# Branch and GLU products in three passes over rounded parts, pad slots out of the gather, output matrix resident before its stage

### What is the reference?

```python
# hybrid_mixer
z = rms_norm(x) @ w_in                        # q, k, v, xr, gr, u and 3 x 1024 gate columns
o_attn = window_attention(q, k, v, sink)      # [512, 512]
o_lru  = gelu(gr) * (h_forward + h_backward)  # [512, 512]
zg     = gelu(y) @ w_glu + b_glu              # [512, 1024], y from the S5 scan
o_ssm  = zg[:, :512] * sigmoid(zg[:, 512:])
proj   = einsum('blkw,kwd->blkd', stack(o_attn, o_lru, o_ssm), w_branch)
x      = x + (sum_k proj_k * sigmoid(gates_k)) @ w_out
# hier_moe: group and expert chosen per token, two experts each
h = silu(xt @ w1[e]) * (xt @ w3[e]);  y += weight * (h @ w2[e])
```

### What does the change do?

The branch and GLU weights now come as 16 more slabs of the same pipeline as `w_in`: rounded by ScalarE, the low part by VectorE. `channels` makes three passes for each row block. The operands are split too: attention output by VectorE as it leaves PSUM, the LRU output in one step `L` ahead of `S` 3 (a ScalarE copy and a VectorE subtraction over 128 x 2048), the gelu output in steps `E`, the GLU output as it is made. The order of the jobs changes: a branch slab serves two products, so branches 1 and 0 run on uneven `d`. The output matrix gets 8 slots of its own in `r1` and is loaded during the GLU. Expert 0's w1 and w3 load at the end of the output product and its split follows the router's exponentials, the low part on VectorE. Unused slots hold row number 512, which the gather's bounds check drops; the gather's buffers are cleared once.

```diff
-    (2, 0): [("M", 2)], (2, 2): [("K", 3), ("Y", 2)], (2, 3): [("Z", 2), ("M", 3)],
-    (2, 5): [("Y", 3)], (2, 6): [("Z", 3)],
+    (2, 0): [("M", 2), ("E", 0)], (2, 1): [("E", 1)], (2, 2): [("K", 3), ("Y", 2)], (2, 3): [("Z", 2), ("M", 3)],
+    (2, 4): [("E", 2)], (2, 5): [("Y", 3)], (2, 6): [("Z", 3), ("E", 3)],
...
-         ("P", ("q", 1)), ("S", 2), ("P", ("q", 2)), ("W", 3), ("P", ("q", 3)), ("S", 3), ("A", 0),
+         ("P", ("q", 1)), ("S", 2), ("P", ("q", 2)), ("W", 3), ("P", ("q", 3)), ("L", 0), ("S", 3), ("A", 0),
...
+    order = [arg for step, arg in EARLY if step == "P"] + [("g", 1, 1)]
+    for n in range(KT // 2):
+        order += [("p", 1, n)] + [("g", 1, d) for d in (2 * n + 2, 2 * n + 3) if d < KT]
+    for n in range(KT // 2):
+        order += [("g", 0, 2 * n), ("g", 0, 2 * n + 1), ("p", 0, n)]
+    order += [("g", 2, d) for d in range(KT)]
+    return order + [("z", n) for n in range(CT)] + [("p", 2, n) for n in range(KT // 2)]
...
# SyncE
+                if key in (("z", 1), ("z", 2), ("z", 3), ("p", 2, 0)):
+                    if key == ("z", 1):
+                        sp.wait_ge(full["tp"], TP.index(("y3", CT - 1)) + 1)
+                    n = 2 * (m - ORDER.index(("z", 1)))
+                    for i in range(n, n + 2):
+                        load_slab(last_slabs, i, WL, wout, last_in)
...
             for h in range(2):
-                expert_w13(h, h)
                 expert_w2(h, h)
             for t in range(NT):
+                if t == NT - 1:
+                    sp.wait_ge(full["big"], BIG.index(("wo", NT - 1, 1)) + 1)
+                    expert_w13(0, 0)
                 sp.wait_ge(h2_ready, t + 1)
                 sp.dma_start(hn2_rows[t * P:(t + 1) * P, :], h2[:, t, :]).then_inc(h2_out, 16)
+            expert_w13(1, 1)
...
# GpSimd
-            nc.gpsimd.memset(blank[:, :, 0:1], 0).then_inc(zero_ready, 1)
+            nc.gpsimd.memset(blank[:, :, 0:1], T).then_inc(zero_ready, 1)
...
-            for c in range(KC):
-                pool.wait_ge(w13_hi, c + 1)
-                nc.gpsimd.tensor_tensor(w13l[:, :, KC_K * c:KC_K * (c + 1)], w13[0][:, :, KC_K * c:KC_K * (c + 1)],
-                                        w13h[:, :, KC_K * c:KC_K * (c + 1)].bitcast(f32), SUB).then_inc(w13_lo, 1)
-
+            nc.gpsimd.memset(xg[:, :, :], 0.0).then_inc(xg_zero, 1)
...
-                                        bass.IndirectOffsetOnAxis(ap=idx[:, b, 0:1], axis=0)).then_inc(xg_in[h], 16)
+                                        bass.IndirectOffsetOnAxis(ap=idx[:, b, 0:1], axis=0),
+                                        bounds_check=T - 1, oob_is_err=False).then_inc(xg_in[h], 16)
...
# TensorE
-            def channels(key, w, rhs, ks):
+            def channels(key, w, rhs, ks, before_k=lambda k: None):
                 bank = pe_bank(pe, "big", key)
                 for k in range(ks):
-                    ins = mmul(bank[:, :], w[:, k, :], rhs[:, k, :], start=(k == 0), stop=(k == ks - 1))
+                    before_k(k)
+                    mmul(bank[:, :], w[0][:, k, :], rhs[0][:, k, :], start=(k == 0), stop=False)
+                    mmul(bank[:, :], w[0][:, k, :], rhs[1][:, k, :], start=False, stop=False)
+                    ins = mmul(bank[:, :], w[1][:, k, :], rhs[0][:, k, :], start=False, stop=(k == ks - 1))
                 ins.then_inc(full["big"], 1)
...
+                pe.wait_ge(olru_lo, 1)
+                if d % 2:
+                    branch(1, d)
+                if d + 1 < KT:
                     project(("g", 1, d + 1))
-                pe.wait_ge(lru_out, CT)
-                branch(1, d)
+                if d % 2 == 0:
+                    branch(1, d)
...
-                    if b == 0:
+                    if b == 0 and d % 2:
+                        branch(0, d - 1)
                         branch(0, d)
...
# ScalarE
+            def lru_high(_):
+                act_e.wait_ge(lru_out, CT)
+                fn(olruh, olru, ACT.Copy).then_inc(olru_hi, 1)
...
+                slab_used(("z", n))
+                act_e.wait_ge(glu_ready, n + 1)
+                fn(ossmh[:, n, :], ossm[:, n, :], ACT.Copy).then_inc(z_hi, 1)
...
# VectorE
+            def lru_low(_):
+                dve.wait_ge(olru_hi, 1)
+                tt(olrul, olru, olruh.bitcast(f32), SUB).then_inc(olru_lo, 1)
...
+                nc.vector.tensor_copy(oatth[:, heads, block_of], values).then_inc(att_hi, 1)
+                dve.wait_ge(att_hi, d + 1)
+                emptying("big", tt(oattl[:, heads, block_of], values, oatth[:, heads, block_of].bitcast(f32), SUB))
...
+                rest_of(("z", n))
+                dve.wait_ge(z_hi, n + 1)
+                tt(ossml[:, n, :], ossm[:, n, :], ossmh[:, n, :].bitcast(f32), SUB).then_inc(z_lo, 1)
...
-            dve.wait_ge(w13_lo, KC)
+            for c in range(KC):
+                w13_parts(0, 0, c)
```

More of the change, by code:

```diff
@@ L158, in plan @@
         big.add(("pv", d), "v")
+        if d % 2:
+            big.add(("p", 1, d), "v")
         if d + 1 < KT:
             big.add(("g", 1, d + 1), "a")
-        big.add(("p", 1, d), "v")
+        if d % 2 == 0:
+            big.add(("p", 1, d), "v")
     for b in (0, 2):
@@ L164, in plan @@
             big.add(("g", b, d), "a")
-            if b == 0:
+            if b == 0 and d % 2:
+                big.add(("p", 0, d - 1), "v")
                 big.add(("p", 0, d), "v")
@@ L206, in sb, with under @@
             return ctx.enter_context(nc.sbuf_tensor(name, shape, dt))
+        def under(name, n):
+            with nc.sbuf_tensor(name, [P, n], f32r) as tensor:
+                return tensor
         def sem(name):
@@ L227, in hybrid_block @@
         HS = SLAB // 2
-        WR, WP, WL = 2, 2, 8
+        WR, WL = 2, 8
         cst = sb("cst", [P, K_END])
@@ L237, in hybrid_block @@
             hnl = early.enter_context(nc.sbuf_tensor("hnl", [P, KT, T], f32r))
-            wplain = early.enter_context(nc.sbuf_tensor("wplain", [P, WP, HS], f32))
+            xhi = early.enter_context(nc.sbuf_tensor("xhi", [P, CT, T], f32r))
             wraw = early.enter_context(nc.sbuf_tensor("wraw", [P, WR, HS], f32))
@@ L248, in hybrid_block @@
             xgTl = experts.enter_context(nc.sbuf_tensor("xgTl", [P, 2, KT, P], f32r))
-        wlate = sb("wlate", [P, WL, HS])
+        sb("splits_end", [P, WL * HS])
         mix = sb("mix", [P, NT * D])
+        act_r = under("act_r", 2 * CT * T)
         act = sb("act", [P, 2 * CT * T])
+        late_r = under("late_r", CT * T)
         late = sb("late", [P, 2176])
         xrp = sb("xrp", [P, CT * (T + CONV - 1)])
+        xc_r = under("xc_r", CT * T)
         xc = sb("xc", [P, CT * T])
@@ L256, in hybrid_block @@
         X = sb("X", [P, 4 * GP * (NC + 1)])
+        U_r = under("U_r", CT * T)
         U = sb("U", [P, G * NC])
@@ L275, in hybrid_block @@
         ossm = U[:, :].rearrange("p (c t) -> p c t", c=CT)
-        branch_in = (oatt, olru, ossm)
+        wout = r1[:, 0:WL * HS].rearrange("p (n w) -> p n w", n=WL)
+        oatth = xch = xhi
+        oattl, olrul = [act_r[:, i * 2048:(i + 1) * 2048].rearrange("p (c t) -> p c t", c=CT) for i in range(2)]
+        xcl = olruh = xc_r[:, :].rearrange("p (c t) -> p c t", c=CT)
+        ossmh = late_r[:, :].rearrange("p (c t) -> p c t", c=CT)
+        ossml = U_r[:, :].rearrange("p (c t) -> p c t", c=CT)
+        branch_in = [(oatth, oattl), (olruh, olrul), (ossmh, ossml)]
         uT = oatt
@@ L368, in hybrid_block @@
         early_in, lru_w_in, late_in = sem("early_in"), sem("lru_w_in"), sem("late_in")
-        raw_in, plain_in, last_in = ([sem(f"{name}_in{i}") for i in range(n)]
-                                     for name, n in (("raw", WR), ("plain", WP), ("last", WL)))
+        raw_in, last_in = ([sem(f"{name}_in{i}") for i in range(n)] for name, n in (("raw", WR), ("last", WL)))
+        att_hi, olru_hi, olru_lo = sem("att_hi"), sem("olru_hi"), sem("olru_lo")
+        y_hi, y_lo, z_hi, z_lo = sem("y_hi"), sem("y_lo"), sem("z_hi"), sem("z_lo")
         x_hi = sem("x_hi")
@@ L391, in hybrid_block @@
         w13_hi, w13_lo, w13_used, idx_in, xg_in = sem("w13_hi"), sem("w13_lo"), sem("w13_used"), [sem("idx_in0"), sem("idx_in1")], [sem("xg_in0"), sem("xg_in1")]
+        xg_zero = sem("xg_zero")
         xg_turned, rows_hi, rows_lo, hid_full, silu_done, hh_ready = sem("xg_turned"), sem("rows_hi"), sem("rows_lo"), sem("hid_full"), sem("silu_done"), sem("hh_ready")
@@ L400, in hybrid_block @@
         w_out_v = w_out.rearrange("(k p) c -> p k c", p=P)
-        raw_slabs, plain_slabs, last_slabs = [], [], []
+        raw_slabs, last_slabs = [], []
         def in_slab(key, col):
@@ L428, in hybrid_block @@
                 q_slab(key[1])
+            elif key[0] == "p":
+                branch_slab(raw_slabs, key[1], key[2])
+            elif key[0] == "z":
+                raw_slabs.append((key, [(lambda w, h=h: w.rearrange("p (k h c) -> p k h c", k=CT, h=2)[:, :, h, :],
```

(97 more changed lines are left out.)

9 lines of the change are left out of this document (2 added, 7 removed).

### Where does the old version spend its time?

One profiled execution on the slowest core, in us unless ns is written; L12 is line 12 of the kernel. 1 busy time (PEld: TensorE's weight loads), 2 busy tenths in 40 slices (PEclk: granted clock), 3 DMA queues, 4 the chain that ended last, 5 costly groups with the idle time before them and its releaser, 6 DMA issues.

```text
span 839.8 us, 9885 instructions
## 1 busy us (share of the span) xinstructions
PE 712.2 (85%) x3396; PEld 479.3 (57%) x3396; DVE 400.1 (48%) x662; ACT 326.0 (39%) x475; POOL 360.1 (43%) x458
## 2 busy tenths in 40 slices
PE   2979899968999999699899999999506999999950
PEld 1866667656666656466677644345505777666620
DVE  3797745373555444452522014121413677766717
ACT  6426666723555521113314300010303556555503
POOL 3382846674777778968900200000451233332110
PEclk9898999979999999899999999999656999999985
DMA  7321122220022033142234752820543799999436
GB/s 226 89 84 51 51 75 52 76 76 26 26 75 76 4 85 89 34 104 63 61 83 108 213 195 76 279 96 25 192 143 112 243 377 361 346 350 361 141 140 263
DMA packets 113935, 116.04 MB, mean 138 GB/s; under 512 B 14700, under 2 KB 100872, under 8 KB 113832
## 3 DMA queue, kind: packets, MB, share of 16 engines
q1 hardware_dynamic: 104384, 99.10, 37.4%
q0 software_dynamic: 6400, 14.88, 5.2%
q10 hardware_dynamic: 3112, 1.54, 0.8%
HBM read 104.94 MB, written 12.66 MB: 140 GB/s over the span
## 4 chain that ended last, share of the span: by engine, by line
PE 54%; POOL 15%; issue 10%; DVE 6%; SPq 5%; ACT 5%; DMA 4%; POOLq 1%; ACTq 1%; DVEq 0%
PE big L816 8%; PE big L1057 7%; PE big L826 6%; PE big L828 5%; PE big L827 5%; PE big L1125 5%; PE tp L796 4%; POOL X L686 3%; POOL X L682 3%; SPq L553 3%; PE sc L1102 3%; PE sc L1104 2%; PE sc L1103 2%; PE big L1001 2%; SPq L557 2%
## 5 line engine op out<-in xcount | busy, mean ns | idle before, releaser
L826 PE MATMUL big<-hnh,wh 128*128 128x512 f32 x336 | 140.0, 417 | 4.7 <-DVE wl L462 4.7
L827 PE MATMUL big<-hnl,wh 128*128 128x512 f32 x336 | 134.3, 400 | 0.0
L828 PE MATMUL big<-hnh,wl 128*128 128x512 f32 x336 | 134.0, 399 | 0.0
L462 DVE TENSOR_TENSOR wl<-wraw,wh 128x1024 fp32r<-128x1024 f32 x36 | 55.8, 1556 | 60.0 <-ACT wh L1202 58.8
L826 PEld LDWEIGHTS big<-hnh,wh 128*128 128x128 f32 x336 | 65.2, 194 | 27.7 <-issue 8.5
L827 PEld LDWEIGHTS big<-hnl,wh 128*128 128x128 f32 x336 | 65.6, 195 | 13.8 <-issue 1.0
L828 PEld LDWEIGHTS big<-hnh,wl 128*128 128x128 f32 x336 | 65.1, 194 | 14.5
L1125 PE MATMUL big<-r,late 128*128 128x512 f32 x128 | 58.1, 596 | 4.6 <-DMA r<-in_moe_w 3.0
L733 POOL TENSOR_TENSOR w13l<-r,w13h 128x1024 fp32r<-128x1024 f32 x4 | 9.4, 2378 | 120.1 <-ACT w13h L1373 120.1
L816 PE MATMUL big<-act,wplain 128*128 128x512 f32 x128 | 57.6, 593 | 0.0
L1102 PE MATMUL sc<-w13h,xgTh 128*128 128x512 f32 x128 | 53.5, 418 | 4.6 <-DVE xgTl L1851 4.6
(11 more groups left out here) (286 smaller groups left out, 1368.6 us busy)
## 6 DMA issues: line engine op xcount, KB each, us to landing
r<-in_moe_w SPq DMA_DIRECT2D x32, 1024.0 KB, 11.9
wraw<-in_w_in SPq DMA_DIRECT2D x38, 512.0 KB, 4.0
h<-in_moe_w SPq DMA_DIRECT2D x8, 1024.0 KB, 12.2
act<-in_moe_w SPq DMA_DIRECT2D x8, 1024.0 KB, 12.8
wlate<-in_w_out SPq DMA_DIRECT2D x8, 512.0 KB, 4.3
r<-in_x SPq DMA_DIRECT2D x4, 512.0 KB, 6.2
wraw<-in_w_in SPq DMA_DIRECT2D x8, 256.0 KB, 3.6
wplain<-in_w_branch SPq DMA_DIRECT2D x4, 512.0 KB, 4.4
```

What stands on the lines that cost most here:

```text
L462: tensor_tensor(wl[:, m % 2, :], wraw[:, m % WR, :], wh[:, m % 2, :].bitcast(f32), SUB).then_inc(lo_done(m)[0], 1)
L826: mmul(bank[:, :], w[0][:, k, :], hnh[:, k, :], start=(k == 0), stop=False)
L827: mmul(bank[:, :], w[0][:, k, :], hnl[:, k, :], start=False, stop=False)
L828: ins = mmul(bank[:, :], w[1][:, k, :], hnh[:, k, :], start=False, stop=(k == KT - 1))
```

### How fast was the old version?

| what | value |
|---|---|
| median time of 3 runs | 838.42 us (838.14 to 838.46) |
| the profiled execution, and its span | 841.52 us, 839.8 us |
| TensorE busy | 712.2 us (85%) |
| VectorE, ScalarE, GpSimd busy | 400.1, 326.0, 360.1 us |
| chain that ended last: TensorE, GpSimd, issue | 54%, 15%, 10% |
| chain: lines of the plain branch and GLU products (L816), of the scan (L682, L686) | 8%, 3% and 3% |
| 320 to 460 us: TensorE busy | 130.46 of 140 |
| 500 to 560 us: TensorE busy | 58.49 of 60 |
| 660 to 720 us (experts): TensorE busy, DMA rate | 20.00 of each 20, 330 to 370 GB/s |
| 720 to 780 us (experts): TensorE busy, DMA rate | 57.3 of 60, 346 to 364 GB/s |
| idle time of TensorE before L1125 for expert weights | 3.0 us in 4 waits |

### What did the forecast say?

TensorE was taken to bound most of the kernel, GpSimd the part between the attention and the S5 kernels. The sum was 838.4 + 3 - 11 + 2 - 2 = about 830.5 us, range 824 to 837 us.

### Did it help?

Change in run time: +0.71%.

The changed kernel took 843.23 us (median of 8 runs, 840.11 to 845.62), the kernel before 837.47 us (8 runs, 833.25 to 838.56). The ratio is 1.0071, with a 95% interval of 1.0044 to 1.0099: slower by 0.7%.

What follows compares the result with a forecast made beforehand.

Steps and rivals of the forecast that it cites:

- three rounded passes are cheaper than a plain float32 product: GLU and branch 2, on a full TensorE: 0.69 us a row block against 0.86 us, 11 us gained.
- the last GLU split: Before branch 2 ends its first product: the last GLU output must be rounded and subtracted, about 1 us.
- a late slab: Slab loads sharing the queue with the output matrix: 1 us lost to a slab that comes late.
- the LRU split costs about 3 us: On VectorE ahead of the GpSimd scan's last chunk inputs: copy and subtraction over 128x2048, partly hidden, cost 3 us.
- More VectorE work may slow the scan a little: GpSimd scan: a slight slowing by added VectorE work, with no size of its own beside the 3 us cost.
- the products saved before the first S5 kernel give nothing: Branch 1 and first products of branch 0: about 10 us saved only lengthens TensorE's first wait for GpSimd.
- The wait for GpSimd was to grow by about 10 us: First S5 kernel: TensorE's wait of 7.18 us for GpSimd's matrices lengthens by the saved products, about 10 us.
- Until the third S5 kernel I count no gain: Stretch up to the third S5 kernel: no gain counted, only the cost of 3 us.
- Expert 4's weights load later, but before the rows arrive: Router: the later load of expert 4's weights still comes before the rows; no cost given.
- The pads: Experts: 4 MB less of gathered pads removes about 2 us of TensorE's about 3 us wait.

### Why was the prediction wrong?

The prediction said 830.5 us, range 824 to 837, faster; measured were 843.2 us against 837.5 us.

The main cause: the change's gains are real, 10.8 us in the stages from the fourth S5 kernel to the slot table and 3.9 us in the experts (both from one pair of traces), but it put three new waits on the path that sets the end, and these took most of them back. A longer GpSimd scan (1.9 us in that pair) and longer GpSimd builds (1.6 us) took the rest. An LRU split (ScalarE copy, VectorE subtraction) ahead of the last chunk inputs starts the GpSimd scan 3.0 us late; with the split moved behind them the ratio fell from 1.0071 to 1.0033, though the two intervals overlap. ScalarE's loads of the S5 matrices stand behind a slab split that waits for TensorE, which costs 5 us (45.6 us between two S5 kernels, 40.7 us with the loads put first). Expert 4's weights load while the slot table is written, which holds the first gather back by 4.5 us (20.9 us from table to gather, 16.4 us with the load held). With all three taken away the same change took 832.7 us, 0.7% faster than the kernel before (838.8 us beside it); with them it is 0.7% slower.

Point by point:

- That three rounded passes are cheaper than a plain float32 product, 0.69 against 0.86 to 0.90 us a row block, was right. From the fourth S5 kernel to the output product the changed kernel needed 9.7 us less (437.69 to 527.25 us for 429.64 to 528.93 us); predicted were 11 less 1 for the last GLU split, whose wait was 0.92 us, and less 1 for a late slab, which did not come: TensorE was idle for 0.4 us at the start of GLU and waited for no slab after it.
- That the LRU split costs about 3 us was right, 2.97 us. "More VectorE work may slow the scan a little" was counted within the same 3 us and was too small. The scan took 1.9 us longer in the changed kernel's trace, and 3.7 and 4.1 us longer in the traces of the two edits of it that leave the scan alone. Seven added VectorE subtractions in the kernel before made its scan 4.6 us longer and the kernel 0.6% slower. So this is a cost of its own.
- That the products saved before the first S5 kernel give nothing, since GpSimd ends last there, was right for the end, but not in its picture. The wait for GpSimd was to grow by about 10 us; it stayed at 7.3 us. TensorE spent the saved time otherwise: it waited for ScalarE's copies (5.8 us instead of 1.2 us) and for VectorE's copy ahead of the scan (4.4 us instead of 1.6 us), and it ran at a lower clock: the granted clock was 0.91 from 260 to 280 us and 0.87 from 300 to 320 us, where it was 1.00 before. None of this moved the first S5 kernel, since TensorE still had 7.3 us to wait there.
- The first step that failed: "Until the third S5 kernel I count no gain" took the stretch as neutral but for the 3 us of the LRU split. It cost 5.5 us more from the second to the third kernel, and 4.9 us of that went away with ScalarE's loads put first. Only TensorE's and GpSimd's work had been added up, and not the order of ScalarE's stream. An instruction that waits for TensorE had been put ahead of loads that were ready.
- The second: "Expert 4's weights load later, but before the rows arrive". They do, but the question was what else uses the DMA engines then. Eight small writes, on which the gather hangs, took a median of 5.6 us to land instead of 3.1 us, and GpSimd waited 6.98 us for them instead of 2.54 us. The Trainium skill, page DMA: Bandwidth & Descriptors, section Issuing engines are not separate DMA queues, has DMAs of all issuing engines interleave on the same 16 DMA engines. By that rule such a load holds up GpSimd's writes, and the trace agrees: with the load held, the wait was 2.52 us.
- The pads (gathered rows for unused slots) were sized by TensorE's waits for weights, 3.0 us, and put at 2 us, which was too small. Left out alone, in the kernel before, they brought the time to 833.1 us against 838.3 us; from the first to the last scatter of the experts it took 144.4 us, against 149.0 and 148.7 us in two traces with the pads gathered. No new wait came with it in that trace. This part of the change alone reaches the time of the whole change with its three waits taken away: 832.7 us, ratio 0.9928 (0.9905 to 0.9951), against 0.9934 (0.9896 to 0.9971). So these runs don't show that the three-pass products bring anything beyond the pads, even with the waits gone; they were not run without the pads. What they give in GLU and branch 2 goes into the longer scan and builds (with the three waits taken away 129.2 us instead of 124.3 us for the scan, 46.6 instead of 44.0 us from it to the second S5 kernel) and into the experts, whose gain from the pads is gone there: 149.0 us from the first to the last scatter. Why was not tried apart; in that run expert 4's weights start only behind the first gather, and TensorE waited 3.6 us for weights, against none with the pads alone.

What stays open: of the timed 5.8 us, the one pair of traces accounts for 3.0 us from the turned input matrices on. Stages with the same code differ between traces, the scan by some 2 us (126.2 to 128.4 us) and the experts of the kernel before by 2.9 us (184.5 and 181.6 us), which is as much as the rest. Two smaller losses of that pair were not tried apart: 1.6 us from the end of the scan to the second S5 kernel, where GpSimd builds matrices, and about 1 us between the table and the gather that stays when expert 4's load is held (16.4 us, against 15.3 us before).

### What carries over to other kernels?

When a change adds steps to engines that are not the bottleneck, add up not only their busy time but their order. For each new wait, ask what stands behind it in that engine's stream and whether something on the path needs it, above all loads and copies for another engine.

Before a large load is moved, list the small transfers on the path at its new time: 2 MB next to eight small writes of a table cost 4.5 us here.

And where GpSimd carries a serial chain, count every long VectorE instruction beside it that has both inputs in SBUF as time on the path, however idle VectorE is: seven of 1.24 us cost 4.6 us here.

### What did the hardware show beyond the expected?

A GpSimd tensor instruction of 0.35 us lasted 1.33 us where it met a VectorE subtraction over 128x1024 with both inputs in SBUF, and 4.6 us of scan went to seven such subtractions, about 0.66 us each. Beside a VectorE instruction with one input in PSUM it kept its 0.35 us. The Trainium skill, page SBUF — State Buffer, section Who interferes with whom, says that a VectorE instruction with two SBUF inputs contends with a GpSimd instruction that reads SBUF, and calls the contention for the shared ports an exclusive lock. The trace agrees: 1.33 us against the subtraction's 1.23 us.

A gap of 2.52 us on TensorE cost about 4.1 us, with what followed it. In the 7 us behind it the mean granted clock was 0.76, and the product there took 7.2 us instead of 5.6 us; with the gap gone the clock stayed at 1.00. The kernel before shows the same once: TensorE stood idle for 2.20 us up to 416.93 us, and the mean granted clock was 0.82 from 420 to 425 us, after 1.00 ahead of the gap.
